# The up projection of a gated MLP as seven half products per tile pair instead of eight

## What was changed

The up projection of one tile `f` is a product of weights of 256 output rows (a and b) by 1024 input rows with 1024 by 1056 activations. It is cut in halves in each direction: four quarters of weights (a or b; input tiles 0 to 3 or 4 to 7) and four quarters of activations (input tiles 0 to 3 or 4 to 7; frames 0 to 527 or 528 to 1055). Before, all eight products of quarters are made. Now seven are, of sums and differences of quarters, and the four results are nested sums of them (Winograd's form of Strassen's scheme), one level deep.

**On PE** one product is `HK` = 4 blocks by three precision terms by two chunks of 264 columns, 24 matmuls of 264 columns; a frame `U f` is seven of them. The down projection (`D g`) keeps its matmuls of 352 columns, in 24 units of six, each in a bank of its own. The order of frames is U0 U1, then U(2g) D(g-1) U(2g+1) for g = 1 to 9, then U20 U21 D9 D10.

**In PSUM** the banks are four regions of two (`ROLES = "XVXWXVX"`). Products 2, 4, 5 and 6 add on top of what their region holds. So each must wait until the partial sum has been read: 2 and 4 and 5 wait for ACT's copies (`ffn_copied`), 6 waits for DVE's second read (`ffn_read`).

**Activations.** The seven operands `op_hi0..6`, `op_lo0..6` (each 4 tiles of 528 columns) are made once, between the output projection and frame 1. The output projection's tiles now come in the order 0 4 1 5 2 6 3 7, and operands 0 and 1 need no part of the last tile. The norm's matmuls stand inside frame 0, between its products 3 and 5.

**Weights.** SP loads quarters of 256 KB. The high parts in the MLP move from POOL to ACT (`pieces_upto`); POOL makes four sums and seven low parts of 128x512 for each U frame.

```diff
+OUT_ORDER = (0, 4, 1, 5, 2, 6, 3, 7)
+HT = T // 2
+HW = HT // 2
+HK = KT // 2
+PRODUCTS = 7
+ROLES = "XVXWXVX"
...
+            def up(f, i, ready=None):
+
+                fr = UP[f]
+                q = fr.piece + i
+                w_h, w_l = piece_hi(q), piece_lo(q)
+                pe.wait_ge(piece_split, q + 1)
+                if f == 0:
+                    pe.wait_ge(evacuated, J_OUT + KT - (i < 3))
+                if free_product(fr, i) > 0:
+                    pe.wait_ge(ffn_read, free_product(fr, i))
+                if i in (2, 4, 5):
+                    pe.wait_ge(ffn_copied, 3 * f + {2: 1, 4: 3, 5: 2}[i])
+                opens = i in (0, 1, 3)
+                for b in range(HK):
+                    if ready is not None:
+                        pe.wait_ge(op_split, ready[0] + ready[1] * b)
+                    col = slice(b * P, (b + 1) * P)
+                    for n, (w, x) in enumerate(((w_h, op_hi), (w_h, op_lo), (w_l, op_hi))):
+                        for c in range(2):
+                            mm = pe.matmul(region(fr, i, c), w[:, col], x[i][:, b, c * HW:(c + 1) * HW],
+                                           start=opens and b == 0 and n == 0, stop=b == HK - 1 and n == 2,
+                                           skip_group_check=not opens)
+                mm.then_inc(ffn_done, 1)
...
+            up(0, 0, ready=(2, 5))
+            up(0, 1, ready=(1, 5))
+            up(0, 2, ready=(4, 5))
+            up(0, 3, ready=(3, 5))
+            norm2(0, bank(0, CW))
+            norm2(1, bank(1, CW))
+            up(0, 4, ready=(5, 5))
+            pe.wait_ge(root_done, 4)
+            norm2(2, bank(0, CW))
+            up(0, 5, ready=(21, 1))
+            up(0, 6, ready=(25, 1))
...
+            def up_frame(f, pending):
+
+                if pending is not None:
+                    scale_b(pending)
+                    read_u4(pending)
+                    ffn_conv(pending)
+                    ffn_mid(pending)
+                    ffn_lo(pending)
+                read_p2(f)
+                read_u3(f)
+                read_p3(f)
+                scale_a(f)
...
+                if fr.kind == "U":
+                    if pending is not None:
+                        ffn_conv0(pending)
+                    copy_p1(fr.n)
+                    pieces_upto(fr.piece + 5)
+                    copy_p5(fr.n)
+                    pieces_upto(fr.piece + 6)
+                    if pending is not None:
+                        ffn_gelu(pending)
+                    copy_u2(fr.n)
+                    pieces_upto(fr.piece + 7)
+                    if pending is not None:
+                        ffn_mid_hi(pending)
+                    pending = fr.n
```

More of the change, by code:

```diff
@@ new lines, in _ @@
+            up(0, 0, ready=(2, 5))
[9 more added lines that the diff above has]
+            up(0, 6, ready=(25, 1))
+            pe.wait_ge(root_done, 6)
+            for fr in FRAME[1:]:
+                if fr.kind == "U":
+                    for i in range(PRODUCTS):
+                        up(fr.n, i)
+                else:
+                    down(fr.n)
@@ new lines, in read_u3, with read_p3 @@
+            def read_u3(f):
+                up_done(f, 4)
+                copied(f, 2)
+                dve.tensor_tensor(b_part(f, True), b_part(f, True), product_out(UP[f], 4), ALU.add).then_inc(ffn_read, 1)
+            def read_p3(f):
+                up_done(f, 5)
+                copied(f, 3)
+                x = product_out(UP[f], 5)
+                for out, v in zip(a_right, (x[:, 0, :], x[:, 1, 0:rest], x[:, 1, rest:HW])):
+                    ins = dve.tensor_tensor(out, v, out, ALU.add)
+                ins.then_inc(ffn_read, 1)
@@ new lines, in _, with low_p @@
+            dve.wait_ge(acc_done, 2 * (KT - 1))
+            dve.memset(a_row[:, 0:2], 0.0).then_inc(link, 1)
+            late_sum(1)
+            late_low(0)
+            read_p2(0)
+            late_low(1)
+            late_sum(2)
+            read_u3(0)
+            late_low(2)
+            late_sum(3)
+            invert2(0)
+            late_low(3)
+            read_p3(0)
+            invert2(1)
+            invert2(2)
+            dve.wait_ge(rms_ready, 2 * CH)
+            scale_a(0)
+            def low_p():
+                for k in range(2):
+                    dve.wait_ge(p_hi_done, k + 1)
+                    dve.tensor_tensor(p_lo[:, k, :], p_raw[:, k, :], p_hi[:, k, :].bitcast(F32), ALU.subtract
+                                      ).then_inc(p_split, 1)
```

596 lines of the change are left out of this document (445 added, 151 removed).

## The computation

```python
def conv_ffn(h, buf, w_up, w_dw, b_dw, w_down):
    up = h @ w_up
    a, b = jnp.split(up, 2, axis=-1)
    full = jnp.concatenate([buf, a], axis=1)
    conv = b_dw + sum(full[:, t:t + L] * w_dw[t] for t in range(CONV_W))
    y = (jax.nn.gelu(conv) * b) @ w_down
    return y, full[:, -(CONV_W - 1):]

# in the layer
x = x + merged @ w_out
ffn_out, new_conv = conv_ffn(rmsnorm(x, g_ffn), conv_buf, w_up, w_dw, b_dw, w_down)
x = x + ffn_out
x = x + (p_i @ w_ple) * jax.nn.sigmoid(rmsnorm(x, g_ple) @ w_ple_gate)
```

## Baseline

| | |
|---|---|
| median of 3 runs | 1628.57 us (1627.37 to 1630.24) |
| the profiled execution, its own time | 1629.12 us |
| its span, first to last instruction | 1627.1 us |
| PE busy | 1576.9 us, 97% |
| DVE, ACT, POOL busy | 752.5, 327.8, 558.2 us |
| granted TensorE clock, mean | 0.99 of full speed |

### One profiled run, no edit

How to read it: one execution, slowest core, us unless ns; L and a number is a source line. 1 busy time by engine, 2 the same in 40 slices (tenths; PEclk the granted TensorE clock), 3 DMA queues, 4 the chain that set the end, 5 groups by cost and what they waited for, 6 DMA issues and landing times.

```text
span 1627.1 us, 23324 instructions
## 1 busy us (share of the span) xinstructions
PE 1576.9 (97%) x10088; PEld 1533.3 (94%) x10088; DVE 752.5 (46%) x956; ACT 327.8 (20%) x541; POOL 558.2 (34%) x282
## 2 busy tenths in 40 slices
PE   7999999999999999999999999999999999999992
PEld 7988888889999999989999999999999999999992
DVE  7665444433231154455434444343344534467555
ACT  5025444443000021122110101001010100113211
POOL 2331311223343433334343433433333434343330
PEclk9999999999999999999999999999999999999996
DMA  6410211101111132121111111111111111111102
GB/s 236 132 37 15 83 69 40 34 27 46 46 40 52 39 111 87 52 66 39 52 39 53 39 52 39 52 40 53 39 52 39 45 47 52 40 44 49 39 14 107
DMA packets 27879, 91.11 MB, mean 56 GB/s; under 512 B 4472, under 2 KB 4480, under 8 KB 27656
## 3 DMA queue, kind: packets, MB, share of 16 engines
q1 hardware_dynamic: 24904, 79.86, 15.7%
q10 hardware_dynamic: 2880, 9.84, 1.6%
HBM read 83.00 MB, written 9.83 MB: 57 GB/s over the span
## 4 chain that ended last, share of the span: by engine, by line
PE 93%; DVE 3%; issue 2%; DMA 1%; ACT 1%; SPq 0%; DVEq 0%
PE ps L524 73%; PE ps L536 4%; PE ps L538 4%; PE ps L537 4%; PE ps L659 2%; PE ps L681 2%; PE ps L633 2%; DMA x_in<-xT 1%; DVE acc L1082 1%; DVE x_res L1448 1%; DVE h_lo L1022 1%; DVE rms L1114 0%; DVE rms L1037 0%; PE ps L601 0%; DVE acc L1031 0%
## 5 line engine op out<-in xcount | busy, mean ns | idle before, releaser
L493 POOL TENSOR_TENSOR w_hi<-w_raw,zero 128x1024 fp32r<-128x1024 f32 x122 | 230.8, 1892 | 1006.6 <-PE ps L524 734.0
L524 PE MATMUL ps<-h_hi,w_hi 128*128 128x352 f32 x1536 | 332.8, 325 | 6.5 <-DVE gap L1036 2.9
L524 PE MATMUL ps<-h_hi,w_lo 128*128 128x352 f32 x1536 | 331.0, 323 | 0.0
L524 PE MATMUL ps<-h_lo,w_hi 128*128 128x352 f32 x1536 | 330.7, 323 | 0.0
L495 POOL TENSOR_TENSOR w_lo<-w_raw,w_hi 128x1024 fp32r<-128x1024 f32 x122 | 325.5, 2668 | 9.6
L524 PEld LDWEIGHTS ps<-h_hi,w_hi 128*128 128x128 f32 x1536 | 261.2, 189 | 9.4 <-issue 9.4
L524 PEld LDWEIGHTS ps<-h_hi,w_lo 128*128 128x128 f32 x1536 | 263.8, 188 | 0.0
L524 PEld LDWEIGHTS ps<-h_lo,w_hi 128*128 128x128 f32 x1536 | 260.8, 188 | 0.0
L1332 DVE TENSOR_TENSOR x_res<-ps,x_res 128x1056 f32<-128x1056 f32 x96 | 120.6, 1256 | 148.2 <-PE ps L524 148.2
L536 PE MATMUL ps<-h_hi,w_hi 128*128 128x352 f32 x480 | 160.3, 334 | 10.1 <-DVE w_lo L1064 8.7
L538 PE MATMUL ps<-h_hi,w_lo 128*128 128x352 f32 x480 | 155.1, 323 | 0.0
(11 more groups left out here) (169 smaller groups left out, 1726.0 us busy)
## 6 DMA issues: line engine op xcount, KB each, us to landing
w_raw<-w_stream SPq DMA_DIRECT2D x124, 512.0 KB, 3.6
x_in<-xT SPq DMA_DIRECT2D x8, 528.0 KB, 9.1
x_res<-xT ACTq DMA_DIRECT2D x8, 528.0 KB, 6.6
o_y<-x_res ACTq DMA_DIRECT2D x8, 528.0 KB, 2.9
bias_lines<-bias_line SPq DMA_DIRECT2D x1, 3072.0 KB
bias_sb<-bias_lines SPq DMA_DIRECT2D x4, 640.0 KB, 5.1
o_v<-vT SPq DMA_DIRECT2D x4, 272.0 KB, 2.1
o_k<-kT SPq DMA_DIRECT2D x4, 272.0 KB, 2.5
```

What stands on the lines that cost most here:

```text
L493: pool.tensor_tensor(w_hi[k][:], w_raw[k][:], zero[:].broadcast_to([P, KT * P]), ALU.add).then_inc(w_hi_done, 1)
L524: mm = pe.matmul(out[:, c, :], w, x[:, c * CW:(c + 1) * CW], start=first and n == 0, stop=last and n == 2)
```

## Forecast, written ahead of the run

The prediction took PE, never idle in the MLP, as the bound: 1629.1 us less 50.0 for fewer columns plus 2.6 at the step into the MLP gave 1581.7 profiled, 1581 us forecast; range 1565 to 1619.7 us.

## On the chip

Run time went down by 3.4%.

The changed kernel takes **1574.37 us** (median of 4 runs, 1572.57 to 1574.81); the kernel before, run beside it, 1629.13 (4 runs, 1627.37 to 1630.24). The ratio is 0.966 (95%: 0.9646 to 0.9679): 54.8 us faster, where 48 were predicted. The profiled execution took 1574.24 us, its span is 1572.5 us, 54.6 less than before.

What follows compares the result with a forecast made beforehand.

Steps and rivals of the forecast that it cites:

- What bounds the kernel: In the MLP, PE is busy 757.8 of 758.0 us, so only the number of matmuls times their distance counts.
- slower rival: MLP matmuls on PE: distance stays 161.9 ns at any width, 85.6 us more, 1717 us; chance 0.12.
- my three values: Distance at 264 columns in up products: 125.2 ns (fixed excess, taken), 121.4 (proportional to columns), 132.2 (shared with weights).
- The weight load's floor: Matmuls on PE: a weight load holds up its matmul some 110 ns, less than any distance considered for 264 columns.
- The down projection at nothing: D frames keep their matmuls at the same width, costing nothing either way while DVE's reads keep up.
- Tail frames at nothing, cover 2.3 us: Twelve U frames with a tail: `read_u3` ends 2.3 us before PE's need at 18.0, so waits cost 0.
- Four port waits: U frame with a tail: DVE's first four two-input passes each wait 1.2 us for POOL, later ones not.
- named as a sign: DVE's taps in the MLP: second near 1.3 us and first near 2.5; both near 2.5 would show DVE's chain as bound.
- The first rival: Twelve U frames with a tail: DVE's chain becomes the bound, PE waits 25 us, 1606 us; chance 0.20.
- The step, +2.6: Step into the MLP: 7.5 us lost against 4.9 before, +2.6 us, with bounds -3 and +8.
- the 2 us for port waits: Frame 0 at the step into the MLP: 2 us added for DVE passes waiting on POOL.
- The sum: Whole kernel: 1629.1 - 50.0 + 2.6 = 1581.7 us profiled, 1581 us as median.

## Review

### Why the prediction was right, and where it was off

The forecast of a faster kernel came true for the reason given, fewer columns on a PE that is never idle. Its terms were off by more than their sum shows, as two errors partly cancel.

- **What bounds the kernel, and that the distance follows the columns**: right. The slower rival, 161.9 ns at any width, was off by 40 ns. The term was mis-sized: 122.3 ns, not 125.2, so -60.7 instead of -50.0 us (22 x 168 matmuls x 2.9 ns). The failed step is the reason for 125.2, that the excess over one column per cycle belongs to each matmul, 15.2 ns at any width: at 264 columns it is 12.3. Of my three values 121.4, excess in proportion to the columns, came closest. By the isolated gap of the Trainium skill, page "TensorE: Matmul & The Clock Gate", section "Back-to-back issue gap", 264 columns would be 112.5 ns, an estimate; the measured 122.3 decides.
- **The weight load's floor**: the reading of the earlier trace rows, some 110 ns and below all three values, was right; the floor measures 111.7 ns. The transposes shown above stood in the same trace and would have set it at 116 ns or less beforehand.
- **The down projection at nothing**: it gave 2.3 us. The distance fell from 161.9 to 160.4 ns at the same width. It goes with the D frame's own order of matmuls; what in it makes the difference was not tested. (The prediction's "264 matmuls per pair" is a slip: a D frame has the 24 x 6 = 144 of the sentence behind it.)
- **Tail frames at nothing, cover 2.3 us**: right in the result, 2.7 measured, and in part by luck. Four port waits were put on the first four passes, but in U4 the second tap (2.23) and the product (2.36) had longer ones than the first tap (1.73), the reverse of what was named as a sign (over all 22 tails the means are 1.50, 1.82 and 1.77). The sum came out since what the product lost, GELU had gained: it ends 8.3 us into the frame, where 9.9 was reckoned. POOL's passes over 512 columns took on average 1.31 and 1.57 (sums), 1.45 and 1.79 us (low parts), not half of 2.4, which makes 43% of the span instead of 40. The first rival (all eight passes delayed, 25 us) did not come.
- **The step, +2.6**: measured +8.5, just beyond the bound of +8. The miss lies in frame 0, which lasts 32.4 us, where some 27 were named; frame 1, at 22.15, is 1.6 over a bare one, and had been given 1. The last low part of operand 6 came at 31.0 us, not at 24.7 + 2. The failed term is the 2 us for port waits: VectorE's passes are drawn out by 9.5 us up to there, while the rest of the chain took some 3 less than reckoned. Besides, a wait was priced at its own length: PE ran at half clock for 6.8 us around the waits, worth up to 3.4.
- **The sum**: -47.4 predicted, -54.6 measured, by 10.7 and 2.3 us more gain in U and D frames and 5.9 more loss at the step. That the total misses by 7 us only is luck in so far as these have opposite signs.

### What to carry to other kernels

Where PE has no idle time, count matmuls and price each as the larger of two values: its columns at one per cycle plus 12 to 15 ns, and the floor of its own weight load. Narrower matmuls pay only down to that floor, and here 10.6 ns were left. Look for the floor in the trace of the kernel before: any narrow matmul with a full weight load shows it. A cheaper product on PE is paid for on the other engines, and the payment comes due at the first frames, where nothing is ahead yet; there, moving instructions handed the wait on, and taking work away from VectorE shortened the first frames by 3.1 us. Price a wait of PE in a dense stretch at more than its length, and put what PE waits for ahead of what is merely older in each queue.
